# Two stacked transformer blocks on one core: loads ordered by need, the last expert's sums joined to the residual, identity products ahead of three waits

## The chip, the cores and the metric

The kernel runs on one core of one Trainium2 chip. The time is device microseconds (us) of one launch, from the first to the last instruction and what lies around them; lower is better. It was timed in three runs before the change: 2445.85 us median, 2442.1 to 2447.5.

The engines are TensorE (PE; its weight loads are shown apart as PEld), VectorE (DVE), ScalarE (ACT), GpSimd (POOL) and SyncE (SP, which here only issues transfers). Everything is float32.

## What is computed

256 tokens of width 1024 go through two blocks of two layers each. The inner recurrences are left out here; the stages are what matters.

```python
def first_block(x, ...):                        # DEPTH = 2
    for l in range(DEPTH):
        x = layer_norm(ALPHA * x + 0.5 * swiglu(x, ffn1_w13[l], ffn1_w2[l]), ln_g[l, 0], ln_b[l, 0])
        m = mixer(x, w_in[l], ...)
        x = layer_norm(ALPHA * x + m, ln_g[l, 1], ln_b[l, 1])
        x = layer_norm(ALPHA * x + 0.5 * swiglu(x, ffn2_w13[l], ffn2_w2[l]), ln_g[l, 2], ln_b[l, 2])
    return x

def second_block(x, c, ...):
    c_act = jax.nn.silu(c)
    for layer in range(DEPTH):
        mod = c_act @ ada_w[layer] + ada_b[layer]
        sh_m, sc_m, gt_m, sh_f, sc_f, gt_f = [...]          # six rows of 1024
        h = modulate(rms_norm(x, norm_mix_g[layer]), sh_m, sc_m)
        x = x + gt_m * hybrid_mixer(h, w_in[layer], ...)
        h = modulate(rms_norm(x, norm_ffn_g[layer]), sh_f, sc_f)
        if layer % 2 == 0:
            f = swiglu_2(h, ffn_w1[0], ffn_w3[0], ffn_w2[0])
        else:
            f = moe_swiglu(h, router_w[0], moe_w1[0], moe_w3[0], moe_w2[0])   # 8 experts, top 2
        x = x + gt_f * f
    return rms_norm(x, final_g)
```

`moe_swiglu` sums the experts' outputs over e with the token's gate: `y = y + gates[..., e:e+1] * swiglu_2(...)`.

## The kernel before

**Weights as a stream.** All weights come as 515 units of at most 128 x 2048 float32 (1 MB) in the order in which TensorE uses them (`unit_plan`). SyncE loads unit n into one of four `raw` slots as soon as the unit four places before has been split. ScalarE copies it in a rounded form to `w_hi` (`split_hi`, L1034), VectorE subtracts to get the rest `w_lo` (`split_lo`, L1421), and each product is three TensorE products: hi by hi, lo by hi, hi by lo (`product`, L427 to L429). There are four split slots too, so the split of unit n waits until TensorE has used unit n-4 (`unit_used`).

**Tokens in two tiles of 128.** Products need x transposed: `turn_tokens` (L532) transposes four 128 x 128 pieces into one PSUM bank against the identity matrix `ident`, ScalarE writes `xt_hi` (L1087), VectorE `xt_lo` (L1494). A feed-forward (`feed_forward_pe`) runs 11 turns: products "up" of two units into bank 0 (tile 0) and bank 1 (tile 1), silu on ScalarE, `hidden` on VectorE, four transposes of it (L463), and the products "down" of one unit a turn later.

**The order** is written out by hand, one program per engine; `emit` only matches the waits. An engine works its own list strictly in order, so an instruction that waits holds up all that stands behind it.

**The start.** SyncE issues x in two halves by tile, then `ident`, then units 0 to 3 (L397, L398, L410). GpSimd issues `cols`, `causal`, `c_row`, `masks` and two layer norm rows with nothing ahead of them (L2115). TensorE waits for x and `ident` together (`first_loaded`), then makes 16 transposes. The first feed-forward takes tile 0 through units 0 and 1, then tile 1 through the same.

**The second block** (`second_block_pe`) begins in each layer with four groups of four transposes: two halves of the modulated row y for each tile, each group behind its own wait on VectorE (L1784 writes what it waits for). Then come the 24 products of the small unit "tail" (256 columns each), whose result `low` ScalarE takes at L1280, and from there on the units of the mixer. `keep_on(bank, n)` (L440 to L443) issues n products of `ident` by itself, 128 columns, into a bank that nobody reads. It is called once, in front of the router's second tile, with n = 20.

**The experts.** Expert e has 11 turns as in a feed-forward, on the tokens gathered for it. In the last expert only one tile of them is filled. In the next expert's turn 0 VectorE adds the expert before into `total` (`sh` and `sc`, `sum_dve`, L2011). After the last expert come the sum, the product with `gt`, the residual, the root mean square norm (`rms_act` L1227, L1229; `rms_dve` L1770, L1772) and the result (L2109).

Of the kernel before, what the change touches and what calls it, by code (L numbers as in the profile page):

```python
# [20 lines left out]
DEPTH = 2  # L21
# [180 lines left out]
def build(nc, w, out):  # L202

    with ExitStack() as ctx:
# [136 lines left out]
        first_loaded, consts_loaded, out_written = sem("first_loaded"), sem("consts_loaded"), sem("out_written")  # L341
# [103 lines left out]
        def feed_forward_pe(f, x_in, between, first_tile=None):  # L445
# [37 lines left out]
            for tile in range(TILES):  # L483
                yield from claim(tile)
# [620 lines left out]
        def constants_act():  # L1105
            act.wait_ge(*(yield const_v, "bounds"))
# [116 lines left out]
        def rms_act(key, tile, after=None):  # L1223
# [3 lines left out]
            act.activation(y[:, tile, :], x[:, tile, :], ACT.Square, accum_out=mine).then_inc(*mod_a.did((key, "square", tile)))  # L1227
# [118 lines left out]
        def experts_act():  # L1346
            for r in range(4):
                gather_act(0, r, 4 + r)
            for x_of in range(EXPERTS):
# [18 lines left out]
                for tile in range(TILES):  # L1368
                    for half in range(2):
                        act.activation(out_hi[:, tile, half * N:(half + 1) * N], banks[4 + 2 * tile + half][:, :],  # L1370
                                       ACT.Copy).then_inc(out_hi_made, 1)

        def scalar_engine():
            for tile in range(TILES):
                for half in range(2):
                    yield from turned_hi(norm_a, (norm_p, ("x", tile, half)), 4 * half, tile, 2 * tile + half,
                                         ("x", "hi", tile, half))
            for l in range(DEPTH):
                if l == 0:
                    split_hi(4)  # L1380
                    act.wait_ge(consts_loaded, 64)
                    act.activation(c_row[:, :], c_row[:, :], ACT.Silu).then_inc(*const_a.did("c"))
# [25 lines left out]
            for tile in range(TILES):  # L1408
                yield from rms_act(("end", 0), tile)
# [157 lines left out]
        def constants_dve():  # L1567
# [768 lines left out]
```

## Time and profile before

| | us |
|---|---|
| median of three runs | 2445.85 |
| lowest, highest | 2442.1, 2447.5 |
| the profiled execution's own time | 2449.15 |
| its span, first to last instruction | 2447.7 |
| TensorE busy | 2338.4 (96%) |
| VectorE busy | 1884.0 (77%) |
| ScalarE busy | 1412.9 (58%) |

The granted TensorE clock is a mean of 0.986. It has two levels, 1.0 (2.4 GHz) and 0.5 (1.2 GHz), and the rows below show where it is at 0.5. In the first 24 us the clock column reads 1.00 although the products run at half pace, since the records of it begin later; there the pitch of the products tells it.

In a timeline a row is: start, duration, engine, line, operation, output<-inputs, shapes, count, and in brackets the engine's idle time before it and what ended it. A row with x4 is four instructions and its duration is of all four. Matmuls overlap, so pitch and not duration is their cost.

### The profile page before, as it was taken

How to read it: one execution, taken by the hardware profiler on the slowest of the kernel's cores; microseconds unless marked ns; L12 is line 12 of the kernel's file. 1: busy time of each engine (PE TensorE's matmuls, PEld its weight loads, DVE VectorE, ACT ScalarE, POOL GpSimd, SP SyncE). 2: the span in 40 equal slices, each digit the busy share in tenths (PEclk: the TensorE clock that was granted, in tenths of full speed). 3: DMA queues.
4: the chain of work that ended last, by engine and by line, in shares of the span. 5: the costliest groups of instructions: out<-in, count | busy, mean ns of one | idle time of the engine just before them, and what ended most of it. 6: DMA issues, size and time to landing. Idle time of an engine off the chain costs nothing.

```text
span 2447.7 us, 27693 instructions
## 1 busy us (share of the span) xinstructions
PE 2338.4 (96%) x11280; PEld 1942.0 (79%) x11280; DVE 1884.0 (77%) x1907; ACT 1412.9 (58%) x1428; POOL 98.3 (4%) x110
## 2 busy tenths in 40 slices
PE   7999999999999999998999989999999999999997
PEld 6888887887888887886888868877878777787775
DVE  6767857676667767676875457789999998999897
ACT  5445754444444754443654436577777777777775
POOL 0000400000000310001100000000000000000000
PEclk9999999999999999999999999999999999999999
DMA  9665446666664455764455544378989898999994
GB/s 369 259 242 186 153 160 271 274 242 230 258 269 164 178 174 190 315 266 159 162 176 205 183 156 163 136 293 326 339 325 355 329 330 300 328 342 330 340 335 182
DMA packets 84769, 611.50 MB, mean 250 GB/s; under 512 B 9568, under 2 KB 9760, under 8 KB 14864
## 3 DMA queue, kind: packets, MB, share of 16 engines
q1 hardware_dynamic: 79488, 591.50, 65.6%
q0 software_dynamic: 5136, 17.92, 2.3%
q8 instruction: 109, 1.79, 0.3%
q14 instruction: 36, 0.29, 0.0%
HBM read 608.29 MB, written 1.10 MB: 249 GB/s over the span
## 4 chain that ended last, share of the span: by engine, by line
PE 67%; DVE 19%; ACT 6%; DMA 6%; issue 2%; POOL 0%; SPq 0%; DVEq 0%; ACTq 0%
PE bank L427 21%; PE bank L429 20%; PE bank L428 20%; DVE w_lo L1421 9%; DMA raw<-in_moe_up 5%; ACT w_hi L1034 3%; PE bank L574 1%; PE bank L463 1%; DVE hidden L2025 1%; PE bank L918 1%; DVE xt_lo L1494 1%; DVE out_lo L1999 1%; DVE ht_lo L2034 1%; PE bank L891 1%; PE bank L893 1%
## 5 line engine op out<-in xcount | busy, mean ns | idle before, releaser
L1421 DVE TENSOR_TENSOR w_lo<-raw,w_hi 128x2048 fp32r<-128x2048 f32 x515 | 1174.6, 2288 | 312.1 <-ACT w_hi L1034 308.7
L1034 ACT ACTIVATE w_hi<-raw 128x2048 fp32r<-128x2048 f32 x515 | 982.8, 1912 | 287.2 <-PE bank L429 245.6
L427 PE MATMUL bank<-w_hi,xt_hi 128*128 128x512 f32 x1744 | 694.4, 398 | 9.8 <-DVE w_lo L1421 5.3
L429 PE MATMUL bank<-w_hi,xt_lo 128*128 128x512 f32 x1744 | 682.6, 391 | 0.0
L428 PE MATMUL bank<-w_lo,xt_hi 128*128 128x512 f32 x1744 | 682.2, 391 | 0.0
L427 PEld LDWEIGHTS bank<-w_hi,xt_hi 128*128 128x128 f32 x1744 | 329.5, 189 | 76.5 <-DVE xt_lo L1494 6.6
L429 PEld LDWEIGHTS bank<-w_hi,xt_lo 128*128 128x128 f32 x1744 | 329.0, 189 | 70.8
L428 PEld LDWEIGHTS bank<-w_lo,xt_hi 128*128 128x128 f32 x1744 | 329.6, 189 | 64.2
L427 PE MATMUL bank<-w_hi,ht_hi 128*128 128x512 f32 x792 | 310.2, 392 | 13.2 <-DVE ht_lo L1449 7.8
L429 PE MATMUL bank<-w_hi,ht_lo 128*128 128x512 f32 x792 | 308.8, 390 | 0.0
L428 PE MATMUL bank<-w_lo,ht_hi 128*128 128x512 f32 x792 | 308.3, 389 | 0.0
L427 PEld LDWEIGHTS bank<-w_hi,ht_hi 128*128 128x128 f32 x792 | 148.7, 188 | 46.7 <-DVE ht_lo L1449 8.9
L429 PEld LDWEIGHTS bank<-w_hi,ht_lo 128*128 128x128 f32 x792 | 148.6, 188 | 31.5
L428 PEld LDWEIGHTS bank<-w_lo,ht_hi 128*128 128x128 f32 x792 | 148.7, 188 | 30.7
L427 PE MATMUL bank<-w_hi,xe_hi 128*128 128x512 f32 x352 | 141.5, 402 | 0.0
L1048 ACT ACTIVATE hidden<-bank 128x256 f32<-128x256 f32 x110 | 42.1, 384 | 169.8 <-PE bank L429 169.8
L429 PE MATMUL bank<-w_hi,xe_lo 128*128 128x512 f32 x352 | 138.9, 395 | 0.0
L428 PE MATMUL bank<-w_lo,xe_hi 128*128 128x512 f32 x352 | 138.9, 394 | 0.0
L1068 ACT ACTIVATE ht_hi<-bank 128x512 fp32r<-128x512 f32 x50 | 29.9, 598 | 173.4 <-PE bank L463 173.4
L1428 DVE SCALAR_TENSOR_TENSOR ada_w<-ada_w,c_row 128x1024 f32<-128x1024 f32 x96 | 116.9, 1218 | 0.0
L1470 DVE TENSOR_TENSOR ht_lo<-bank,ht_hi 128x512 fp32r<-128x512 f32 x50 | 34.6, 692 | 95.7 <-ACT ht_hi L1068 95.7
L427 PE MATMUL bank<-xt_hi,w_hi 128*128 128x256 f32 x336 | 98.1, 292 | 3.0 <-DVE xt_lo L1494 3.0
(335 smaller groups left out, 2260.2 us busy)
## 6 DMA issues: line engine op xcount, KB each, us to landing
raw<-in_moe_up SPq DMA_DIRECT2D x176, 1024.0 KB, 6.7
raw<-in_ffn_up SPq DMA_DIRECT2D x88, 1024.0 KB, 8.6
raw<-in_moe_down SPq DMA_DIRECT2D x88, 1024.0 KB, 6.9
raw<-in_mix_in SPq DMA_DIRECT2D x60, 1024.0 KB, 5.0
ada_w<-in_ada SPq DMA_DIRECT2D x32, 1536.0 KB, 6.5
raw<-in_ffn_down SPq DMA_DIRECT2D x44, 1024.0 KB, 6.4
raw<-in_dense_up SPq DMA_DIRECT2D x22, 1024.0 KB, 5.0
raw<-in_mix_out SPq DMA_DIRECT2D x16, 1024.0 KB, 5.0
```

The source lines that it names most:

```text
L427: pe.matmul(dst, hi_l, hi_r, start=start, stop=False, skip_group_check=skip)
L428: pe.matmul(dst, hi_l, lo_r, start=False, stop=False, skip_group_check=skip)
L429: return pe.matmul(dst, lo_l, hi_r, start=False, stop=stop, skip_group_check=skip)
L463: last = pe.transpose(banks[2][:, k * SEQ + tile * P:k * SEQ + (tile + 1) * P], hidden[:, tile, k * P:(k + 1) * P], ident[:, :])
L574: last = pe.matmul(banks[2 + tile][:, h * P:(h + 1) * P], k_of(h)[:, cut], q_of(h)[:, cut], start=True, stop=True)
L891: pe.matmul(banks[b][:, k * SEQ:(k + 1) * SEQ], h_hi[:, tile, cut], to_slot[:, tile, :], start=tile == 0, stop=False)
L1034: act.activation(hi_unit(n), raw_unit(n), ACT.Copy).then_inc(hi_made, 1)
L1048: act.activation(silu_a[:, tile, :], banks[tile][:, 0:FF_CHUNK], ACT.Silu).then_inc(silu_made, 1)
L1068: act.activation(ht_hi[:, :, :], bank_rows(2), ACT.Copy).then_inc(ht_hi_made, 1)
L1421: dve.tensor_tensor(lo_unit(n), raw_unit(n), hi_unit(n).bitcast(F32), ALU.subtract).then_inc(lo_made, 1)
L1428: dve.scalar_tensor_tensor(part, part, 1.0, c_row[:, :], ALU.mult, ALU.mult, accum_out=mods[:, at:at + 1]).then_inc(ada_used, 1)
L1470: dve.tensor_tensor(ht_lo[:, :, :], bank_rows(2), ht_hi[:, :, :].bitcast(F32), ALU.subtract).then_inc(ht_lo_made, 1)
```

## The change

1. **First loads.** SyncE issues `ident` first, then x of tile 0, unit 0, x of tile 1, units 1 to 3. Each has its own semaphore (`ident_loaded`, `x_loaded[tile]`). TensorE runs 8 identity products after `ident`, transposes tile 0, runs 8 more, transposes tile 1, runs 6 more. ScalarE and VectorE split unit 0 between the two tiles. The first feed-forward's turn 0 now takes both tiles through unit 0, then both through unit 1.
2. **Small loads.** GpSimd waits for unit 0 before `cols` and `causal`, for unit 2 before `c_row`, for unit 12 before `masks` and for unit 20 before the layer norm rows. What reads them moves back: silu of `c_row` and the memset of `ones_col` into `constants_act` and `constants_dve`, the cast of `masks` to the end of the latter.
3. **Last expert.** In turns 2 to 9 of the last expert VectorE runs `early_sum_dve`, one 128 x 512 operation a turn: it multiplies `total` by `gt` and adds it to x. The last `sum_dve` then takes bank times gate times `gt` and adds it to x, by halves. ScalarE loads the root's table ahead (`ready_the_root`), and the final norm goes by tile.
4. **Identity products.** `keep_on(2, 24)` in front of the waits of the second block: both tiles in layer 0, tile 1 in layer 1.

```diff
         def sync_engine():
-            for tile in range(TILES):
-                sp.dma_start(x[:, tile, :], w["x"][tile]).then_inc(first_loaded, 16)
-            sp.dma_start(ident[:, :], w["ident"]).then_inc(first_loaded, 16)
+            sp.dma_start(ident[:, :], w["ident"]).then_inc(ident_loaded, 16)
+            sp.dma_start(x[:, 0, :], w["x"][0]).then_inc(x_loaded[0], 16)
             for n, (src, _) in enumerate(stream):
+                if n == 1:
+                    sp.dma_start(x[:, 1, :], w["x"][1]).then_inc(x_loaded[1], 16)
...
+            if f == 0:
                 for u in range(2):
-                    pe.wait_ge(*(yield x_in(tile, u)))
-                    up(0, tile, u)
-                if tile == 0:
-                    yield from between()
+                    for tile in range(TILES):
+                        if u == 0:
+                            yield from claim(tile)
+                        pe.wait_ge(*(yield x_in(tile, u)))
+                        up(0, tile, u)
...
         def second_block_pe(l):
             for tile in range(TILES):
+                if l == 0 or tile:
+                    keep_on(2, 24)
...
         def tensor_engine():
-            pe.wait_ge(first_loaded, 16 * (TILES + 1))
-            for tile in range(TILES):
+            pe.wait_ge(ident_loaded, 16)
+            for tile in range(TILES):
+                keep_on(7, 8)
+                pe.wait_ge(x_loaded[tile], 16)
                 for half in range(2):
                     turn_tokens(x, range(4 * half, 4 * half + 4), tile, 2 * tile + half).then_inc(
                         *norm_p.did(("x", tile, half)))
+            keep_on(7, 6)
...
                     if x_of == 0:
                         dve.tensor_scalar(dst, bank[:, :], gate, None, ALU.mult).then_inc(summed, 1)
+                    elif x_of == EXPERTS - 1:
+                        dve.scalar_tensor_tensor(dst, bank[:, :], gate, gt[:, half * N:(half + 1) * N],
+                                                 ALU.mult, ALU.mult).then_inc(summed, 1)
+                        dve.wait_ge(summed, 4 * x_of + 2 * tile + half + 1)
+                        dve.tensor_tensor(x[:, tile, half * N:(half + 1) * N], x[:, tile, half * N:(half + 1) * N], dst,
+                                          ALU.add).then_inc(*mod_v.did((("end", 0), "x", tile) if half else None))
...
+        def early_sum_dve(i):
+
+            tile, half, step_of = i // 4, i // 2 % 2, i % 2
+            cut = slice(half * N, (half + 1) * N)
+            part = total[tile][:, cut]
+            if step_of == 0:
+                dve.wait_ge(gt_loaded, 16 * 2 * DEPTH)
+                dve.wait_ge(summed, 4 * (EXPERTS - 1))
+                dve.tensor_tensor(part, part, gt[:, cut], ALU.mult).then_inc(*mod_v.did())
+            else:
+                dve.wait_ge(*mod_v.last())
+                dve.tensor_tensor(x[:, tile, cut], x[:, tile, cut], part, ALU.add).then_inc(*mod_v.did())
...
+                    if x_of == EXPERTS - 1 and 2 <= j < FF_TURNS - 1:
+                        early_sum_dve(j - 2)
...
-            for tile in range(TILES):
-                dve.tensor_tensor(y[:, tile, :], total[tile][:, :], gt[:, :], ALU.mult).then_inc(*mod_v.did())
+            dve.wait_ge(gain_loaded, 16)
+            for tile in range(TILES):
+                yield from rms_dve(("end", 0), tile)
                 dve.wait_ge(*mod_v.last())
-                dve.tensor_tensor(x[:, tile, :], x[:, tile, :], y[:, tile, :], ALU.add).then_inc(
-                    *mod_v.did((("end", 0), "x", tile)))
-            for tile in range(TILES):
-                yield from rms_dve(("end", 0), tile)
...
         def gpsimd_engine():
+            pool.wait_ge(raw_loaded[0], 16)
             load(cols[:, :], w["cols"], consts_loaded)
             load(causal[:, :], w["causal"], consts_loaded)
+            pool.wait_ge(raw_loaded[2], 16)
             load(c_row[:, :], w["c"].partition_broadcast(P), consts_loaded)
-            load(masks_f, w["masks"], consts_loaded)
+            pool.wait_ge(raw_loaded[0], 16 * 4)
+            load(masks_f, w["masks"], masks_loaded)
+            pool.wait_ge(raw_loaded[0], 16 * 6)
```

**Where instructions moved.** Three places show it. First, ScalarE at the start, before and after: `xt_hi` is the transposed x, `w_hi` the split of units 0 to 3.

```order
L1087 ACTIVATE xt_hi<-bank 128x4x128 [waits norm_p] x4
L1034 ACTIVATE w_hi<-raw 128x2048 [waits raw_loaded_0]
L1034 ACTIVATE w_hi<-raw 128x2048 [waits raw_loaded_1]
L1034 ACTIVATE w_hi<-raw 128x2048 [waits raw_loaded_2]
L1034 ACTIVATE w_hi<-raw 128x2048 [waits raw_loaded_3]
```

```order
L1103 ACTIVATE xt_hi<-bank 128x4x128 [waits norm_p] x2
L1050 ACTIVATE w_hi<-raw 128x2048 [waits raw_loaded_0]
L1103 ACTIVATE xt_hi<-bank 128x4x128 [waits norm_p] x2
L1050 ACTIVATE w_hi<-raw 128x2048 [waits raw_loaded_1]
L1050 ACTIVATE w_hi<-raw 128x2048 [waits raw_loaded_2]
L1050 ACTIVATE w_hi<-raw 128x2048 [waits raw_loaded_3]
```

Unit 0 is now split behind two of the four copies of x, not behind all four; VectorE's list has the same shape. Second, TensorE at the top of the second block's layer 0, before and after, between the last product of a feed-forward and the tail unit (`bank<-ident` alone is an identity product, `bank<-ident,y` a transpose).

```order
L429 MATMUL bank<-w_hi,ht_lo 128x512
L532 MATMUL bank<-ident,y 128x128 [waits mod_v]
L532 MATMUL bank<-ident,y 128x128 x3
L532 MATMUL bank<-ident,y 128x128 [waits mod_v]
L532 MATMUL bank<-ident,y 128x128 x3
L532 MATMUL bank<-ident,y 128x128 [waits mod_v]
```

```order
L446 MATMUL bank<-ident 128x128 x24
L543 MATMUL bank<-ident,y 128x128 [waits mod_v]
L543 MATMUL bank<-ident,y 128x128 x3
L543 MATMUL bank<-ident,y 128x128 [waits mod_v]
L543 MATMUL bank<-ident,y 128x128 x3
L446 MATMUL bank<-ident 128x128 x24
L543 MATMUL bank<-ident,y 128x128 [waits mod_v]
```

Each block of 24 stands ahead of a tile's first wait; nothing stands ahead of the second half's wait or of the tail's. Third, VectorE at the end, before and after.

```order
L2011 SCALAR_TENSOR_TENSOR sh<-bank,gates,sh 128x512 [waits scattered] x2
L2011 SCALAR_TENSOR_TENSOR sc<-bank,gates,sc 128x512 [waits scattered] x2
L2100 TENSOR_TENSOR y<-sh,gt 128x1024 [waits gt_loaded,summed]
L2102 TENSOR_TENSOR x<-x,y 128x1024 [waits mod_v]
L2100 TENSOR_TENSOR y<-sc,gt 128x1024
L2102 TENSOR_TENSOR x<-x,y 128x1024 [waits mod_v]
```

```order
L2034 SCALAR_TENSOR_TENSOR sh<-bank,gates,gt 128x512 [waits scattered]
L2037 TENSOR_TENSOR x<-x,sh 128x512 [waits summed]
L2034 SCALAR_TENSOR_TENSOR sh<-bank,gates,gt 128x512 [waits scattered]
L2037 TENSOR_TENSOR x<-x,sh 128x512 [waits summed]
L2034 SCALAR_TENSOR_TENSOR sc<-bank,gates,gt 128x512 [waits scattered]
L2037 TENSOR_TENSOR x<-x,sc 128x512 [waits summed]
L2034 SCALAR_TENSOR_TENSOR sc<-bank,gates,gt 128x512 [waits scattered]
L2037 TENSOR_TENSOR x<-x,sc 128x512 [waits summed]
```

Four operations of 1024 elements behind the sums became four of 512 among them; eight of 512 stand in the last expert's turns.

## Rows read from the trace of the kernel before

**Rows 1.** The page's chain of work that ended last: shares of the span by engine.
```profile
PE 67%; DVE 19%; ACT 6%; DMA 6%; issue 2%; POOL 0%; SPq 0%; DVEq 0%; ACTq 0%
```

**Rows 2.** Timeline of the start, 0 to 16 us.
```profile
0.74 0.86 SPq L397 DMA_DIRECT2D x<-in_x  x2
...
6.73 3.67 PE L532 MATMUL bank<-ident,x 128*128 128x128 f32 x16 [6.73 <-DMA ident<-in_ident]
7.88 0.60 ACT L1087 ACTIVATE xt_hi<-bank 128x512 fp32r<-128x512 f32 x1 [5.86 <-PE bank L532]
...
11.28 1.91 ACT L1034 ACTIVATE w_hi<-raw 128x2048 fp32r<-128x2048 f32 x1 [0.24 <-DMA raw<-in_ffn_up]
...
15.73 0.76 PE L427 MATMUL bank<-w_hi,xt_hi 128*128 128x512 f32 x1 [5.32 <-DVE w_lo L1421]
```

**Rows 3.** Issues to landing in 0 to 45 us: KB, median us; then bytes in 4 to 6 us.
```profile
x<-in_x SPq DMA_DIRECT2D x2, 512.0 KB, 4.4
...
ident<-in_ident SPq DMA_DIRECT2D x1, 64.0 KB, 5.0
```
```profile
4.00:6.00 2.00, 1.00 1.07 402
```

**Rows 4.** TensorE by stretch at the start: length, busy (instructions), clock, DMA share, GB/s.
```profile
15.70:21.40 5.70, 5.67 (x13) 1.00 1.01 418
21.70:29.60 7.90, 7.90 (x35) 1.00 1.02 431
```

**Rows 5.** Second block, layer 0: timeline of its waits, then TensorE by stretch.
```profile
1153.95 1.12 PE L532 MATMUL bank<-ident,y 128*128 128x128 f32 x4 [4.91 <-DVE y L1784]
...
1155.46 1.11 PE L532 MATMUL bank<-ident,y 128*128 128x128 f32 x4 [0.39 <-DVE y L1784]
...
1159.78 1.06 ACT L1087 ACTIVATE xt_hi<-bank 128x512 fp32r<-128x512 f32 x2
...
1161.59 1.11 PE L532 MATMUL bank<-ident,y 128*128 128x128 f32 x4 [5.01 <-DVE y L1784]
...
1163.10 2.47 DVE L1494 TENSOR_TENSOR xt_lo<-bank,xt_hi 128x512 fp32r<-128x512 f32 x4
```
```profile
1149.10:1151.40 2.30, 0.00 (x0) 1.00 0.45 175
...
1165.70:1171.80 6.10, 6.08 (x28) 0.50 0.85 287
```

**Rows 6.** The same in layer 1.
```profile
1466.41 1.11 PE L532 MATMUL bank<-ident,y 128*128 128x128 f32 x4 [5.22 <-DVE y L1784]
...
1467.92 1.11 PE L532 MATMUL bank<-ident,y 128*128 128x128 f32 x4 [0.40 <-DVE y L1784]
```
```profile
1470.50:1475.60 5.10, 5.06 (x24) 0.50 0.78 251
```

**Rows 7.** The clock elsewhere, TensorE by stretch; then its identity products before the router.
```profile
595.10:597.10 2.00, 0.00 (x0) 1.00 0.90 250
...
598.50:601.70 3.20, 3.20 (x9) 0.50 0.98 392
...
908.80:912.00 3.20, 1.98 (x18) 1.00 0.99 402
```
```profile
1574.70:1578.00 3.30, 3.30 (x18) 0.50 0.60 212
1578.10:1580.10 2.00, 2.00 (x19) 1.00 0.71 268
```

**Rows 8.** VectorE and TensorE in one turn of the last expert, busy as before.
```profile
2366.51:2375.06 8.55, 8.14 (x7) 1.00 0.97 355
```

**Rows 9.** The end: VectorE's operations on the chain.
```profile
2432.77 1.40 DVE L2011 SCALAR_TENSOR_TENSOR sh<-bank,gates,sh 128x512 f32<-128x512 f32 x2
...
2435.52 1.23 DVE L2100 TENSOR_TENSOR y<-sh,gt 128x1024 f32<-128x1024 f32 x1
...
2442.47 2.48 DVE L2109 SCALAR_TENSOR_TENSOR y<-x,rstd,final_row 128x1024 f32<-128x1024 f32 x2
```

More of the change, by code:

```diff
@@ L340, in build @@
         raw_loaded = [sem(f"raw_loaded_{i}") for i in range(RAW_SLOTS)]
-        first_loaded, consts_loaded, out_written = sem("first_loaded"), sem("consts_loaded"), sem("out_written")
+        x_loaded, ident_loaded = [sem(f"x_loaded_{i}") for i in range(TILES)], sem("ident_loaded")
+        consts_loaded, out_written = sem("consts_loaded"), sem("out_written")
+        masks_loaded = sem("masks_loaded")
         ln_loaded, mix_loaded, slots_loaded = sem("ln_loaded"), sem("mix_loaded"), sem("slots_loaded")
@@ L481, in down @@
                     last.then_inc(down_done, 1)
-            for tile in range(TILES):
-                yield from claim(tile)
+            if f == 0:
                 for u in range(2):
-                    pe.wait_ge(*(yield x_in(tile, u)))
-                    up(0, tile, u)
-                if tile == 0:
-                    yield from between()
+                    for tile in range(TILES):
[5 more added lines that the diff above has]
+                for tile in range(TILES):
+                    yield from claim(tile)
+                    for u in range(2):
+                        pe.wait_ge(*(yield x_in(tile, u)))
+                        up(0, tile, u)
+                    if tile == 0:
+                        yield from between()
             for j in range(FF_LAST):
@@ L1105, in constants_act @@
         def constants_act():
+            act.wait_ge(consts_loaded, 48)
+            act.activation(c_row[:, :], c_row[:, :], ACT.Silu).then_inc(*const_a.did("c"))
             act.wait_ge(*(yield const_v, "bounds"))
@@ L1221, in mixer_1_act, with rms_act @@
             yield from norm_hi_act(("b", l), 1, (6, 7))
-        def rms_act(key, tile, after=None):
+        def rms_act(key, tile, after=None, squares=None):
             mine = rstd[:, tile:tile + 1]
             act.wait_ge(*(yield after or (mod_v, (key, "x", tile))))
-            act.activation(y[:, tile, :], x[:, tile, :], ACT.Square, accum_out=mine).then_inc(*mod_a.did((key, "square", tile)))
+            act.activation(y[:, tile, :] if squares is None else squares, x[:, tile, :], ACT.Square, accum_out=mine).then_inc(*mod_a.did((key, "square", tile)))
             act.wait_ge(*(yield mod_v, (key, "var", tile)))
@@ L1371, in experts_act @@
                                        ACT.Copy).then_inc(out_hi_made, 1)
+            ready_the_root()
         def scalar_engine():
@@ L1377, in scalar_engine @@
                                          ("x", "hi", tile, half))
+                split_hi(tile + 1)
             for l in range(DEPTH):
@@ L1408, in scalar_engine @@
             for tile in range(TILES):
-                yield from rms_act(("end", 0), tile)
+                yield from rms_act(("end", 0), tile, squares=total[tile][:, :])
         lo_to = [0]
@@ L1567, in constants_dve @@
         def constants_dve():
+            dve.wait_ge(consts_loaded, 48)
+            dve.memset(ones_col[:, :], 1.0).then_inc(*const_v.did("one"))
             L = lambda i: lb[:, i, :]
@@ L1605, in constants_dve @@
             did(dve.tensor_scalar(R(0), R(0), RG_C, None, ALU.mult))
+            yield
+            dve.wait_ge(masks_loaded, 16)
+            dve.tensor_copy(flat(masks), masks_f).then_inc(*const_v.did("masks"))
         def take_scores(own, index, chain_p, chain_v, what):
@@ L2052, in vector_engine @@
                                          ("x", "lo", tile, half))
-            dve.wait_ge(first_loaded, 16 * (TILES + 1))
+                split_lo(tile + 1)
+            split_lo(3)
             yield from scale_x(("x", 1, 1))
             split_lo(4)
-            dve.wait_ge(consts_loaded, 64)
-            dve.memset(ones_col[:, :], 1.0).then_inc(*const_v.did("one"))
-            dve.tensor_copy(flat(masks), masks_f).then_inc(*const_v.did("masks"))
             for l in range(DEPTH):
@@ L2096, in vector_engine @@
             yield from experts_dve()
-            dve.wait_ge(summed, 4 * EXPERTS)
-            dve.wait_ge(gt_loaded, 16 * 2 * DEPTH)
-            for tile in range(TILES):
-                dve.tensor_tensor(y[:, tile, :], total[tile][:, :], gt[:, :], ALU.mult).then_inc(*mod_v.did())
-                dve.wait_ge(*mod_v.last())
-                dve.tensor_tensor(x[:, tile, :], x[:, tile, :], y[:, tile, :], ALU.add).then_inc(
-                    *mod_v.did((("end", 0), "x", tile)))
+            dve.wait_ge(gain_loaded, 16)
             for tile in range(TILES):
                 yield from rms_dve(("end", 0), tile)
-            dve.wait_ge(gain_loaded, 16)
-            dve.wait_ge(*mod_v.last())
-            for tile in range(TILES):
+                dve.wait_ge(*mod_v.last())
                 dve.scalar_tensor_tensor(y[:, tile, :], x[:, tile, :], rstd[:, tile:tile + 1], final_row[:, :],
```

3 lines of the change are left out of this document (1 added, 2 removed).

## Prediction

> **What bounds the kernel now.** I read the chain of the whole span first: two thirds of it are TensorE, and only 6% are waits for transfers [rows 1]. TensorE is busy 96% of the span, so the change can win only where it is not busy, or busy at half clock. I then read the three places that the edits touch.
>
> At the start, the timeline shows TensorE's first transpose at 6.73 and its first real product at 15.73 [rows 2]; turn 0's 48 products end at 29.60 [rows 4]. The wait is a chain of one after the other: unit 0 lands at 11.3, ScalarE splits it, VectorE takes the rest. From split to product is 15.73 - 11.28 = 4.45. Transfers run at 402 GB/s meanwhile [rows 3], so order decides who waits. The first 13 products take 5.7 us, a pitch near 0.43; the next 35 take 7.9 us, 0.226 [rows 4]. That is the half clock and the full one.
>
> In the second block TensorE waits for VectorE's rows. The clock is still at 0.50 for 6.1 us of uninterrupted products from 1165.7 [rows 5]. In layer 1 it is 5.1 us from 1470.5 [rows 6].
>
> At the end the last sums begin at 2432.77 and the last result ends at 2442.47 + 2.48 = 2444.95 [rows 9]; what follows is the output's transfer.
>
> **The start, costed.** x of 512 KB lands 4.4 us after its issue, `ident` behind it 5.0 us [rows 3]. Alone and first, `ident` saves the 1.3 us that 512 KB take at 402 GB/s: 4.4 - 1.3 + 0.2 = 3.3 us after 0.74, so it lands near 4.0; the bound above is 0.74 + 5.0 = 5.7. x of tile 0 is behind it at 5.5, unit 0 (1 MB, 2.6 us) at 8.1, x of tile 1 at 9.4, unit 1 near 12.5 with the small loads.
>
> An identity product of float32 is two records: the router's stretch has 0.217 us a record at half clock (18 with overlap in 3.3 us) and 0.11 at full [rows 7]. A transpose is one record: 16 took 3.67 us [rows 2]. So 8 products are 16 x 0.217 = 3.5 us, from 4.0 to 7.5. They delay the transposes of tile 0, whose x is there at 5.5: the 2 us are the price of this edit. Eight transposes end at 9.2; the copies to `xt_hi` follow 1.15 us behind the first of each four [rows 2], the second ends near 10.0, and ScalarE splits unit 0 there, which landed at 8.1. If the clock has risen by then, it is 9.3. Now 11.28. VectorE has only two copies ahead of its half, and the first product comes 4.45 later: 13.8 to 14.45. TensorE is busy with 60 records from 4.0 on until 12.3 to 13.9, uninterrupted for longer than any half-clock stretch of products in the rows (6.1, [rows 5]), so I take the clock as full at the first product. 48 x 0.227 = 10.9 gives an end at 24.7 to 25.35, now 29.60: 4.25 to 4.9 gained. Unit 1 is split by 18.0 and needed at 19.9, because the new order takes both tiles through unit 0. I take 4.6. With `ident` at 5.7 it is 2.9; with it at 3.4, 5.2.
>
> The small loads leave GpSimd's queue later, which takes them out of units 1 to 3; nothing waits for them before turn 1, and there they sit behind 11 us of products. If a transfer were late there, up to its wait would return. The silu of `c_row` and the cast move under the same products. All this I cost at nothing.
>
> **The second block, costed.** A block of 24 is 48 x 0.11 = 5.3 us at full clock, 10.4 at half. Layer 0, tile 0: from 1149.1 to 1154.4, where the row is ready at 1153.95, and ScalarE takes those transposes only at 1159.78: no cost. Tile 1: from the end of the transposes issued at 1155.46, about 1155.9, to 1161.2, ready at 1161.59: no cost [rows 5]. Behind that nothing fills TensorE: it waits 0.4, then 1.1, then 2.2 us until VectorE's four `xt_lo` end at 1165.57, with 0.9 us of transposes between. The start of the tail is thus not moved. It gains only if the clock is still full. The rows show that a fall comes easily: it fell at 598.4, shortly after 2.0 idle us, and rose only after 3.2 us of uninterrupted work; it held at 908.8, where 16 transposes and 1.2 idle us make up most of the stretch [rows 7]. 3.7 idle us in 4.5 are worse than either. So I expect it to fall around the tail's start and to rise after 3.2 to 6.1 us of products. The gain is 0 at worst and half of 6.1, 3.1, at best; with the shortest rise it is (6.1 - 3.4) / 2 = 1.4. I take 0.9.
>
> Layer 1: the block stands only before tile 1, from 1461.2 (1466.41 less its wait of 5.22) to 1466.5; the row is ready at 1466.41 [rows 6]. Idle behind it are 0, 1.1 and 1.6 us, a shorter hole. The last four transposes are on the path here, and at full clock they take 0.5 us less. Bounds: 0 and 2.6 + 0.5 = 3.1. It is nearer to the row that held, so I take 1.9. Behind the tail TensorE has hardly a wait of its own in either layer, so what is won stays.
>
> **The Trainium skill against a row.** The stretch 908.8 to 912.0 has 16 transposes and two products, and its clock stays at 1.00 [rows 7]. The Trainium skill, "TensorE: Matmul & The Clock Gate", section "Part 4: PE-mode transpose", says that transposes do not engage the full clock, since they do not count as busy work. By the row the transposes help to keep it; by the page they would not, and the start and layer 1 would stay at half clock. That is the second rival below.
>
> **The last expert, costed.** A turn is 8.55 us, in which TensorE has no gap and VectorE is busy 8.14 [rows 8]. An added operation of 512 elements is half of 1.23 [rows 9], 0.62. Idle are 0.41, and another 0.2 lie in splits drawn out by waiting. So eight turns grow by 0 to 8 x 0.21 = 1.7; if nothing absorbed it, 5.0. TensorE has units ahead, so I take 0.3.
>
> **The end, costed.** Now 4 sums (2.75), 4 x 1.23, then two norms and two results of 1.24. After: four pairs, each a sum of 0.69, an addition of 0.62 and 0.15 for the wait between them, 2432.8 + 5.9 = 2438.7 [rows 9]. ScalarE's square of tile 0 is done by then and the root's table, 1.28 us, is loaded already. Variance, root, reciprocal take 0.7; result 0 ends at 2440.65; the same small steps for tile 1 and its result of 1.24 end at 2442.6 (0.7 is an estimate for three small steps). That is 2.35 earlier; 1.7 if ScalarE's second square comes late. I take 2.3.
>
> **Sum.** 4.6 + 0.9 + 1.9 - 0.3 + 2.3 = 9.4. Against the profiled execution, 2449.15 - 9.4 = 2439.75. That execution is 3.3 above the median of the runs, and its half-clock stretches at the start and in layer 0 are near the long end of those that I saw, so about 0.6 of the gain is its bad luck. Against the median: 2445.85 - 8.8 = **2437.0**.
>
> **Rivals.**
> - *Full clock through both tails.* For it: the hole in layer 1 is short. Against: the hole in layer 0. 2.2 and 1.2 more: 2433.6.
> - *Transposes do not count for the clock, so it stays low at the start.* Then 60 records take 13 us, from 4.0 to 17.0, the first product is 1.3 later than now, and the clock rises about 3 us earlier in turn 0. The start gains 0.8, layer 1 nothing: 2.8 of 8.8 are left with the end and the rest, 2443.0. Against it: 3.3 us of identity products were followed by a rise at 1578.1 [rows 7]. For it: 3.67 us of transposes at the start were not.
> - *The added operations are on the path in the last expert.* Splits come later, `hidden` with them, and the transposes wait. All 5.0 instead of 0.3: 2441.7.
> - *Slower.* The identity products in front of tile 1 run at half clock. It is decided by the clock at 1155.9 and 1461.2. Behind a block that fell to half in the middle of tile 0's products (ending at 1157.3), tile 1's takes 10.4 us to about 1169.7, 8.1 late; in layer 1 it ends at 1471.6, 5.2 late. 13.3 lost, the start's 0.8 and the end's 2.0 kept: 2456.3. Against it, again: the router's identity products raised the clock themselves.
>
> **Chances.** Forecast 0.62, full clock 0.13, cold start 0.12, VectorE on the path 0.08, slower 0.05. Less than 0.2%, 4.9 us, can hardly be told from no change. The forecast and the full clock lie beyond that but for three hundredths; of the cold start and the VectorE case four in ten do. That gives faster 0.80, same 0.15, slower 0.05. The bounds of the unknown costs (start 2.9 to 5.2, tails 0 to 6.2) reach from 2432 to 2442, which takes in most of the third and fourth case.
>
> **What would show it.** The first transpose near 7.5, the first product near 14.2 at a pitch of 0.23, and turn 0 ending near 25. The clock column at 1.00 up to about 1164 and 1468, and the length of the half-clock stretch behind. Turns of the last expert at 8.6. Result 1 ending about 10 us after the last sums begin, and the span 2.8 later. I am wrong if the first product runs at 0.43, if a block of 24 takes 10 us, or if the turns grow by more than 0.2.

## The result, and the profile after

The changed kernel takes 2431.48 us (median of 5 runs, 2423.18 to 2435.13) against 2447.49 for the kernel before (5 runs, 2442.1 to 2450.11): a ratio of 0.9935, interval 0.9921 to 0.9948. That is 15.9 us less, 12.7 to 19.3, where I had forecast 8.8 less. Timed again beside other kernels (e7_after_again, below) it came out at 0.9945, 0.9930 to 0.9960, 13.5 us less. So the sign was right, and between 5 and 7 us of gain are missing from my sum.

The profiled execution took 2435.13 us, its span 2433.8, against 2449.15 and 2447.7. The page after, beside the chain of [rows 1]:

```profile
PE 2351.0 (97%) x11468; PEld 1957.0 (80%) x11468; DVE 1885.6 (77%) x1915; ACT 1412.9 (58%) x1429; POOL 98.2 (4%) x110
...
PE 68%; DVE 20%; ACT 6%; DMA 5%; issue 2%; POOL 0%; DVEq 0%; ACTq 0%
```

TensorE is busy 12.6 us more and the whole is 13.9 us shorter: the added work stands in old gaps, as meant. Now the same places as in [rows 2], [rows 5], [rows 6] and [rows 9].

The start, timeline after:

```profile
2.66 3.79 PE L446 MATMUL bank<-ident 128*128 128x128 f32 x16 [2.66 <-DMA ident<-in_ident]
...
6.24 1.33 PE L543 MATMUL bank<-ident,x 128*128 128x128 f32 x8
...
7.41 1.95 PE L446 MATMUL bank<-ident 128*128 128x128 f32 x16
...
8.14 1.91 ACT L1050 ACTIVATE w_hi<-raw 128x2048 fp32r<-128x2048 f32 x1
...
11.35 1.92 ACT L1050 ACTIVATE w_hi<-raw 128x2048 fp32r<-128x2048 f32 x1 [0.32 <-DMA raw<-in_ffn_up]
...
12.52 0.47 PE L430 MATMUL bank<-w_hi,xt_hi 128*128 128x512 f32 x1 [0.95 <-DVE w_lo L1439]
...
24.62 0.65 PE L466 MATMUL bank<-ident,hidden 128*128 128x128 f32 x4 [0.94 <-DVE hidden L1461]
```

`ident` is there at 2.66, the first product starts at 12.52 and not at 15.73, and it runs at full clock: the second block of 8 identity products takes 1.95 us where the first took 3.79. Turn 0's products are 5.92 us earlier at their end than before (the 21st product on, matched by its number in both traces), 5.33 in the second profile of this kernel. Part of that is the luck of the one profile of the kernel before. Nine other kernels below start as it does or differ only in the small loads, and their turn 0 is 0.5 to 1.5 us ahead of it, 0.9 in the mean.

The second block after, TensorE by stretch (length, busy, clock, DMA share, GB/s): the last product of a feed-forward to the two blocks, the tail unit of layer 0, then layer 1 before and in its tail unit.

```profile
1143.00:1150.00 7.00, 6.38 (x57) 1.00 0.02 5
1150.00:1157.00 7.00, 5.41 (x45) 1.00 0.38 87
1158.30:1163.90 5.60, 5.56 (x26) 0.50 0.74 279
1459.00:1464.20 5.20, 2.52 (x20) 1.00 0.77 239
1464.30:1467.70 3.40, 3.40 (x19) 0.50 0.73 245
```

The clock now holds through both waits and falls only around the tail units. In layer 0 the whole tail unit still runs at half clock, as in [rows 5]; in layer 1 it is half for 3.4 us and no longer for 5.1 [rows 6].

The end after, VectorE and ScalarE in the timeline:

```profile
2421.86 0.74 DVE L2034 SCALAR_TENSOR_TENSOR sh<-bank,gates,gt 128x512 f32<-128x512 f32 x1
...
2426.80 0.69 DVE L2037 TENSOR_TENSOR x<-x,sc 128x512 f32<-128x512 f32 x1
...
2427.70 1.04 ACT L1245 ACTIVATE sc<-x 128x1024 f32<-128x1024 f32 x1
...
2429.84 1.28 DVE L2143 SCALAR_TENSOR_TENSOR y<-x,rstd,final_row 128x1024 f32<-128x1024 f32 x1
```

From the start of the last sums to the end of result 1 it is 2431.12 - 2421.86 = 9.3 us, where it was 2444.95 - 2432.77 = 12.2 [rows 9].

**What the sum had left out** stands in the stage of the experts, which the change hardly touches. There the kernel before shows this (timeline, TensorE, expert 4 counted from 0; line 918 transposes `hidden` in turn 0, right behind a branch):

```profile
2016.70 0.39 PE L952 MATMUL bank<-out_lo,from_slot 128*128 128x512 f32 x1
2018.73 0.30 PE L918 MATMUL bank<-ident,hidden 128*128 128x128 f32 x1 [1.64 <-issue]
2023.02 0.48 PE L918 MATMUL bank<-ident,hidden 128*128 128x128 f32 x1 [3.98 <-issue]
```

"issue" means that TensorE waited for nothing that the profile shows. It waits 1.6 us behind the branch, makes one transpose, and waits 4.0 more. From within that wait on the clock is at half for 6.8 us. From the 8,060th to the 8,180th product (those of `product`, counted in each trace; 1989 to 2030 us here) the kernel before takes 7.7 us more than the quickest of the first six kernels profiled, the changed kernel 1.1 more. That is the size of what I missed.

### The profile page after: what moved, and what is told of

The parts are those of the page before. It is cut to its first block, busy times and chain, and to the rows that moved or that the text cites. A ratio compares the mean times of both kernels' runs of the same rounds, so it can differ in the third digit from the quotient of the medians.

```text
span 2433.8 us, 28080 instructions
## 1 busy us (share of the span) xinstructions
PE 2351.0 (97%) x11468; PEld 1957.0 (80%) x11468; DVE 1885.6 (77%) x1915; ACT 1412.9 (58%) x1429; POOL 98.2 (4%) x110
## 4 chain that ended last, share of the span: by engine, by line
PE 68%; DVE 20%; ACT 6%; DMA 5%; issue 2%; POOL 0%; DVEq 0%; ACTq 0%
PE bank L430 21%; PE bank L432 21%; PE bank L431 21%; DVE w_lo L1439 9%; DMA raw<-in_moe_up 4%; ACT w_hi L1050 3%; PE bank L585 1%; PE bank L466 1%; DVE hidden L2067 1%; PE bank L931 1%; DVE xt_lo L1512 1%; DVE ht_lo L2076 1%; DVE out_lo L2022 1%; PE bank L904 1%; PE bank L906 1%
```

## Experiments

Each kernel was timed in turn with the kernel before. Ratios are to that one, and 0.001 is 2.4 us. "Before" had 11 to 35 runs, the others 5 to 12.

### Each part alone

The four parts of the change as the section on it numbers them, each put into the kernel before by itself.

> Only part 1 of the change (order of the first loads, identity products and both tiles through unit 0 at the start). Parts add: the trace after gives the start 5.9 us (offset of the products after turn 0), so 5.9 below the kernel before, 2441.5 against 2447.5. Rival, the parts prop each other up (the small loads at time 0 delay units 0 to 3): first product later than 12.5 and a gain of 3 to 4.5. Rival, an early start is worth more than its own offset (the missing 5 to 6 us come from here): 9 or more below.

> Only part 2 (small loads by their need). Parts add: 0 to 1 below before, since the first split waits for unit 0 behind x, and little else changes. Rival, the small loads in front of units 0 to 3 are where the surplus comes from: 2 to 5 below.

> Only part 3 (sums joined to the residual, norm by tile). Parts add: the end from the start of the last sums to the end is 3.0 shorter in the trace after, so 3.0 below before, less at most 0.5 for longer turns of the last expert. Rival, the eight early operations delay the last expert by more: 0 to 1.5 below. Rival, the surplus is here: 5 or more below.

> Only part 4 (identity products in the second block). Parts add: layer 0 0.2 and layer 1 1.0 in the trace after, so 1.2 below before. Rival, the identity products also spare later falls of the clock (1574 to 1595 and 2021 to 2028 in before), where the surplus comes from: 4 or more below and fewer half-clock stretches behind 1480.

| | ratio | interval | us |
|---|---|---|---|
| e1_start | 0.9990 | 0.9979 to 1.0000 | -2.4 |
| e2_small | 0.9989 | 0.9979 to 0.9999 | -2.7 |
| e3_end | 0.9986 | 0.9977 to 0.9995 | -3.4 |
| e4_tails | 0.9966 | 0.9954 to 0.9978 | -8.3 |

The four add up to 16.8, but not as I had shared them out. Part 4 has half of all, though its own trace shows only 3.6 us of gain in both tails. The start, forecast as the largest, is nearly nothing alone. Its trace says why: ScalarE's split of unit 1, and TensorE's transposes at the end of turn 0, in e1_start:

```profile
15.38 1.92 ACT L1047 ACTIVATE w_hi<-raw 128x2048 fp32r<-128x2048 f32 x1 [2.02 <-DMA raw<-in_ffn_up]
...
27.49 0.75 DVE L1457 TENSOR_TENSOR hidden<-bank,hidden 128x256 f32<-128x256 f32 x2
28.29 0.73 PE L465 MATMUL bank<-ident,hidden 128*128 128x128 f32 x4 [2.80 <-DVE hidden L1457]
```

With the small loads at time 0, unit 1 lands 4.0 us later than in the changed kernel (15.38 against 11.35). So VectorE's splits end late, the cast of `masks` (0.75 us) also stands in front of `hidden`, and TensorE waits 2.8 us for it, after which the clock falls for 3.4 us. Products were 4.7 us early at the 21st, 2.25 at the 49th, 0.6 at the 101st, 0.4 at 500 us, where kernels with the old start and no part 1 show 0.3 to 1.4 against the same profile. So the rival holds in which parts 1 and 2 need each other, and it went further than expected: nothing of the start is left.

e4_tails differs from the kernel before in the stage of the experts too: its wait of 4 us at expert 4 was gone. Nothing that e4_tails executes there differs. But its TensorE code is 288 instructions longer ahead of the experts. A product of `ident` is 4 instructions: the changed kernel's page counts 188 matmuls and 188 weight loads more for 94 products. That page also counts 110 "instruction" packets in queue q8, and each is 16,384 bytes. I took 256 instructions for one packet by dividing 1.80 MB by the page's 28,080 instructions, which is 64 bytes each; but that count is of all engines and leaves out branches. A count that doesn't mix engines gives the same: ahead of 1590 us, where the experts' branches begin, 253 matmuls and weight loads of TensorE lie on average between the start of one packet and the next in the kernel before, 252 in the changed one. So q8 carries TensorE's code. The next runs test whether the place of the code in the packets matters.

### Instructions that are never executed

Every expert has at most 128 tokens, so the body for more is never entered. There I put products that no run executes; they only move what lies behind.

```diff
                 with pe.If(branch_on(x_of)):
+                    if x_of == 0:
+                        keep_on(2, 72)
                     expert_up_pe(x_of, 0, True)
```

> The kernel before with 72 identity products (as many as part 4 adds) in a branch of expert 0 that is never taken (all experts have at most 128 tokens): nothing more is executed, but all of TensorE's code behind lies as far back as in e4_tails. Theory, where code lies decides the waits behind the experts' branches: 3 to 6 below before (half or more of e4_tails' 8), and TensorE's long waits after branches as in e4_tails (near 2.1 and 2.6 at experts 5 and 6, counted from 0) in place of 4.0 at expert 4 (at 2023). Rival, code's place does nothing and e4_tails owes its whole gain to the clock: within 1.5 of before, a wait near 4.0 at 2023 still there.

> The same with 94 products, as many as parts 1 and 4 add together, so TensorE's experts' code lies as in the changed kernel. Theory of the code's place: 3 to 8 below before, with the longest waits after branches as in the changed kernel (3.2 at expert 2, 2.8 at expert 5). Rival: within 1.5 of before.

> The changed kernel once more, for its time against the kernel before in the same company as the others, and for a second profile. Both theories: 14 to 19 below before. The start's offset is fixed by order: products after turn 0 again 5.9 early. Layer 0's tail has either 2.7 (clock full) or 0.2 (clock fallen) of gain, by the luck of the moment; the place of code says that the long waits after branches stand at the same experts as in the first profile of this kernel (2 and 5).

> The changed kernel without part 4, with 72 identity products in the branch never taken, so that the experts' code lies as in the changed kernel. What is left out is the clock's part of part 4 alone: theory, 1.5 to 4 slower than the changed kernel (0.2 to 2.7 in layer 0, 0.9 in layer 1), so 11 to 15 below before. Rival, all of part 4's 8 us is the clock's: 8 slower than the changed kernel, 8 to 10 below before.

| | ratio | interval | us |
|---|---|---|---|
| e5_pad72 | 0.9984 | 0.9975 to 0.9993 | -3.9 |
| e6_pad94 | 0.9978 | 0.9969 to 0.9986 | -5.4 |
| e7_after_again | 0.9945 | 0.9930 to 0.9960 | -13.5 |
| e8_no_tails | 0.9954 | 0.9939 to 0.9970 | -11.3 |

A kernel that does nothing else than the one before is 5.4 us quicker, 3.4 to 7.6. At expert 4 in e6_pad94 (timeline, TensorE):

```profile
2015.58 0.39 PE L952 MATMUL bank<-out_lo,from_slot 128*128 128x512 f32 x1
2017.37 0.41 PE L918 MATMUL bank<-ident,hidden 128*128 128x128 f32 x2 [1.40 <-issue]
2017.54 0.48 PE L427 MATMUL bank<-w_hi,xt_hi 128*128 128x512 f32 x1
```

The 1.4 us behind the branch stay, the 4 us are gone, and so is the fall of the clock. The detail of my expectation was wrong in part. Longer waits directly at the branch do not stand at the same experts in two profiles of one place of the code. The changed kernel had them at experts 2 and 5 (3.21 and 2.77), its second profile at 1 and 5 (2.04 and 1.85), e6_pad94 at 3 and 5 (2.30 and 2.00), e8_no_tails nowhere above 1.5. A second wait, some products behind the branch, is fixed by the place: the 4 us at expert 4, and in e4_tails and e5_pad72, which share a place, 2.06 and 2.33 us at the same product of expert 5. So e5_pad72 keeps a part of what e6_pad94 is rid of, which agrees with its smaller gain, though the intervals overlap. What part 4 is worth beside its place: e4_tails less e5_pad72 is 8.3 - 3.9 = 4.4 us, and e8_no_tails against e7_after_again 2.2, with intervals that overlap.

### Bringing the wait back, and the parts in the same place

> The changed kernel with 34 more identity products in the branch never taken. Code comes in packets of 16,384 bytes (110 of them, 1.80 MB for 28,080 instructions, so 64 bytes each and 256 in a packet); a product is 4 instructions, so 94 + 34 = 128 products are two packets exactly and the experts' code stands in its packets as in the kernel before. Theory, the place within a packet decides: a wait of about 4.0 us returns behind expert 4's branches (near 2008) and the kernel is 3 to 6 slower than the changed one, 2435 to 2438 where that is 2432. Rival, only the distance as such or chance: within 2 of the changed kernel, long waits anywhere.

> The changed kernel with two more blocks in each layer of the second block: 4 identity products before tile 1's second half, 7 before the tail unit, and 42 in the branch never taken so that the experts' code keeps its place in its packets (64 products, one packet). Theory, the half clock in the tails comes from the holes behind tile 1's block (0.9 and 2.0 us idle): both tails at full clock in the profile, 0.5 to 3 below the changed kernel. Rival, the clock falls by what lies elsewhere: half-clock stretches in the tails as before (6.8 and 3.4 us), no gain. Rival, the blocks come late and hold up the transposes: 0.5 to 1 slower.

> Parts 1 and 2 together, and 72 products never run, so TensorE's experts' code lies as in the changed kernel and in e6_pad94. Theory, the two parts need each other (alone the start kept 0.6 of its 4.7 us by 500 us): products after turn 0 5.3 to 5.9 early and still so at 500 us, 5 to 6 below e6_pad94, 10 to 11 below before. Rival, the start's gain is lost later on the way: 2 to 3 below e6_pad94.

> Part 4 alone, and 22 products never run, so TensorE's experts' code lies as in the changed kernel and in e6_pad94. Theory: 1 to 5 below e6_pad94 by the clock in the tails (layer 0 0.2 or 2.7, layer 1 0.8 to 2.2), 7 to 9 below before. Rival, all of e4_tails' 8 us are the clock's: 8 or more below e6_pad94.

e10_plug, the edit in `second_block_pe`:

```diff
                 for half in range(2):
+                    if tile and half:
+                        keep_on(2, 4)
                     pe.wait_ge(*(yield mod_v, ("h", l, tile, half)))
...
+            keep_on(2, 7)
             pe.wait_ge(lo_made, n + 1)
```

| | ratio | interval | us |
|---|---|---|---|
| e9_pad34 | 0.9956 | 0.9942 to 0.9970 | -10.8 |
| e10_plug | 0.9931 | 0.9918 to 0.9945 | -16.9 |
| e11_start_small | 0.9950 | 0.9937 to 0.9964 | -12.2 |
| e12_tails_place | 0.9968 | 0.9957 to 0.9979 | -7.8 |

The wait is back in e9_pad34, 3.99 us where it was 3.98 (timeline, TensorE, expert 4; then by stretch, with the clock after the busy time):

```profile
2009.84 0.30 PE L931 MATMUL bank<-ident,hidden 128*128 128x128 f32 x1 [1.42 <-issue]
2014.12 0.47 PE L931 MATMUL bank<-ident,hidden 128*128 128x128 f32 x1 [3.99 <-issue]
```
```profile
2014.10:2019.30 5.20, 5.18 (x13) 0.50 0.10 41
```

Kernels whose experts' code stands as in the one before show it each time: 3.98, 4.06 (e2_small), 4.04 (e3_end), 3.99. e9_pad34 is 2.7 to 5.1 us slower than the changed kernel by that one's two ratios, where 3 to 6 was expected; the intervals overlap, so it is the trace that shows the return and not the time.

e10_plug fills the two holes behind tile 1's block. TensorE by stretch, layer 0's tail unit and layer 1's:

```profile
1157.80:1163.50 5.70, 5.30 (x44) 1.00 0.58 218
1455.00:1466.00 11.00, 10.73 (x93) 1.00 0.78 210
```

Both run at full clock, and from the last feed-forward product to behind the tail it is 2.7 and 2.4 us shorter than before. But the changed kernel gets as much in its second profile (2.7 and 2.4) without the filling, and 0.2 and 0.9 in its first. So this one profile agrees with the theory that the holes let the clock fall, and doesn't show it. The total, 1.0 to 3.4 us below the changed kernel's two ratios, is inside their intervals, and the granted clock over all runs is hardly higher (0.993 to 0.995 in e10_plug, 0.992 to 0.995 in the changed kernel).

On one place of the code, e6_pad94's: parts 1 and 2 together are 6.8 us (12.2 less 5.4). Their trace is 5.7 ahead of the kernel before after turn 0 and 5.5 at 500 us, and 4.2 and 4.1 ahead of e6_pad94's. Part 4 is 2.4. The rival for part 4 (8 or more) is out, that for the start (2 to 3) at the edge of what the intervals allow. Part 3 can be read here too, since e8_no_tails is e11_start_small with part 3: 11.3 against 12.2, so no gain at all, with intervals that overlap widely.

### Where in a packet

> The kernel before with 11 products (44 instructions) in the branch never taken. Counted from the order of TensorE's instructions, the code from one expert's branches to the next's is 2,772 instructions, 10 packets of 256 and 212, so each expert's entry stands 44 earlier in its packet than the one before it. Theory, a wait of about 4 us comes where an entry has the place that expert 4's has in the kernel before: 44 more instructions bring expert 5 there, so 4.0 us near 2128, none at expert 4, the same time as before within 2. Rival, only expert 4 or only total length matters: 4.0 at expert 4 again, or none.

> 31 products (124 instructions): by the count, expert 1's entry has the bad place (three experts before expert 4 at 44 each is 132, less than a packet of 256 by 124). Theory: about 4 us near 1709, none behind at 2020, the same time as before within 2. The changed kernel stands only 4 instructions from here (120) and had no such wait, so the rival, with as much behind it: no long wait, 3 to 6 below before as e6_pad94.

> 4 products (16 instructions): expert 4's entry stands 16 further on in its packet. If the bad place is wider than 16 instructions on this side, 4 us near 2023 again and the same time as before; if not, no long wait and 3 to 6 below before.

| | ratio | interval | us | longest wait behind a branch |
|---|---|---|---|---|
| f1_pad11 | 1.0002 | 0.9993 to 1.0011 | +0.5 | 3.78, expert 5 |
| f2_pad31 | 0.9975 | 0.9962 to 0.9988 | -6.1 | 1.98, expert 5 |
| f3_pad4 | 0.9979 | 0.9968 to 0.9990 | -5.1 | 3.06, expert 1 |

f1_pad11 puts the wait where it was foretold (timeline, TensorE, expert 5), and gains nothing:

```profile
2123.24 0.41 PE L918 MATMUL bank<-ident,hidden 128*128 128x128 f32 x2 [1.49 <-issue]
2123.40 0.48 PE L427 MATMUL bank<-w_hi,xe_hi 128*128 128x512 f32 x1
2127.66 0.59 PE L428 MATMUL bank<-w_lo,xe_hi 128*128 128x512 f32 x1 [3.78 <-issue]
```

Two transposes and a product run here before the wait, one transpose in the kernel before: the entry stands a few instructions ahead of a boundary, and the boundary is what is waited at. Sixteen instructions further on (f3_pad4) expert 4's wait is 1.2 and the gain is there. f2_pad31 falls to its rival: by my count expert 1 should have waited 4 us and waited 1.9.

The traces of all kernels say why, and how wide the bad place is. e1_start has 22 products more than the kernel before, 88 instructions, so by the count expert 6 has the bad place, and it does wait (timeline, TensorE):

```profile
2232.06 0.41 PE L928 MATMUL bank<-ident,hidden 128*128 128x128 f32 x2 [1.20 <-issue]
...
2236.70 0.50 PE L430 MATMUL bank<-w_lo,xt_hi 128*128 128x512 f32 x1 [3.29 <-issue]
```

These are all second waits on "issue" of over 0.1 us behind the entries of experts 1 to 7, in all 17 profiles, by the number of transposes and products between the entry and it; the last column runs from the first transpose to the end of the wait:

| | expert | in between | second wait, us | in all, us |
|---|---|---|---|---|
| before, e2_small, e3_end, e9_pad34 | 4 | 1 | 3.98 to 4.06 | 4.3 to 4.4 |
| f1_pad11 | 5 | 3 | 3.78 | 4.4 |
| e1_start | 6 | 6 | 3.29 | 4.6 |
| e4_tails, e5_pad72 | 5 | 9 | 2.06, 2.33 | 4.1, 4.4 |
| e1_start | 1 | 11 | 0.69 | 5.2 |
| f3_pad4 | 5 | 17 | 0.49 | 4.4 |
| f2_pad31 | 2 | 18 | 0.32 | 4.4 |
| e10_plug, e12_tails_place | 2 | 20 | 0.17, 0.13 | 4.7 |

So the code behind a boundary is there some 4.4 us after the entry, and what TensorE can do meanwhile is taken off the wait. With 17 or more in between hardly anything is left. At 2 instructions for each transpose or product, these places fit entries that stand 48 to 49 instructions earlier from expert to expert (an estimate), not the 44 of my count. By that, f2_pad31 has expert 1's entry about a dozen instructions behind a boundary and not ahead of one, and its second wait stands at expert 2. f1_pad11 has one more, 1.10 us at expert 0 with 9 in between, where TensorE had first waited for VectorE. And the time of e1_start, with a second wait of its own, is not free of the place either.

One packet of code is fetched in just the wait of 3.98 us. Queues in the kernel before from 2019.0 to 2020.6, then from 2020.6 to 2022.0 (q8 is TensorE's code):

```profile
q1 hardware_dynamic: 92, 0.67, 115.7%
```
```profile
q1 hardware_dynamic: 53, 0.39, 78.0%
q8 instruction: 1, 0.02, 4.2%
```

The Trainium skill, "Runtime: NRT & Kernel Launch", section "Instruction fetch mechanics", has the mechanism: code is fetched ahead in blocks of 256 instructions, in sequence, and a taken branch to a block that is not there must fetch it first. The traces agree, with 0.9 to 1.7 us behind most branches (99 of 119 in 17 profiles). The same section of the Trainium skill calls the crossing of a block boundary mostly hidden. Here it was not, right behind a branch: 3.98 us, with one transpose to hide it.

## Why the prediction was off

- **"TensorE is busy 96% ... so the change can win only where it is not busy, or busy at half clock": true, and then read too narrowly.** I read the three places that the edits touch. TensorE's largest unexplained wait, 3.98 us at 2023.02, with a half-clock stretch of 6.8 behind it, was in the trace of before, and I asked of no instruction what its mere presence does to code behind it. The step that failed is that the sum has no term for the place of the code; it stood at nothing without a reason, and measures 5.4 us (3.4 to 7.6, e6_pad94). With it, 8.8 becomes 14.2, between the two measurements of 13.5 and 15.9. No rival named it; all of them were about work on the engines.
- **The terms that were named came out 1 us too high together.** By the traces, and net of what kernels without the part show by chance, they are 4.6 for the start, 0.9 and 1.0 for the tails, -1.8 and 3.0 for the last expert and the end: 7.7, where 8.8 was forecast. With the place of the code that is 13.1, just under the two measurements. The next points take them one by one.
- **The start: 4.6 forecast, 5.3 to 5.9 in six traces against the one profile of the kernel before, 5.5 in the mean.** That profile's start is 0.9 slower than the mean of nine others, so the gain is nearer to 4.6. The mechanism was right, with the full clock at the first product. That the size fits is in part luck: I put the landing of `ident` near 4.0, from the difference to x's 4.4, and it came at 2.66, with the first product at 12.5 to 13.1 and not at 13.8 to 14.45; but I also took the slow start of that profile as the rule. "All this I cost at nothing" was right for the small loads in this kernel, but it hid that the start hangs on them: without part 2 only 0.4 of it was left at 500 us (e1_start), which is chance, with it 5.5 (e11_start_small).
- **Layer 0's tail: 0.9 forecast, of two sorts in fact.** Over five profiles with part 4, the stretch from the last feed-forward product to behind the tail gained 0.2 to 0.3 us in three (the changed kernel, e9_pad34, e12_tails_place) and 2.7 in two (e7_after_again, e4_tails). The clock either falls in the hole or doesn't. Ten kernels without part 4 show 0.1 to 0.6 there by chance, 0.3 in the mean, so the 0.2 to 0.3 are nothing. The bounds of 0 and 3.1 held, and the mean of 1.25, or 0.9 net of chance, is my value; that is luck, as no single profile is near it.
- **Layer 1's tail: 1.9 forecast.** 0.9 in four of these profiles, 2.4 in one, so a mean of 1.2, or 1.0 net of the 0.2 that kernels without part 4 show. I had leaned on the row that held at 908.8 [rows 7], but in four of five the clock fell.
- **The last expert: 0.3 forecast, 1.8 measured.** From the 9,401st product to the last it is 78.0 us as a mean of 11 profiles without part 3 (77.5 to 79.0), and 79.8 of 6 with it (78.4 to 81.0). That is 0.23 a turn, beyond the 0.2 at which I had said I would be wrong. "TensorE has units ahead, so I take 0.3" failed: the 0.41 us that VectorE is idle in a turn [rows 8] did not take in an operation of 0.62, and the whole of my upper bound of 1.7 came. Most of it is seen where TensorE waits for `hidden` in this stretch: 0.3 us in all as a mean without part 3, 1.5 with it. VectorE in 68 us of the last expert (length, busy time and count, clock), in e3_end with the early operations and in e6_pad94 without:

```profile
2352.00:2420.00 68.00, 63.37 (x53) 1.00 0.83 303
```
```profile
2352.00:2420.00 68.00, 59.88 (x46) 1.00 0.79 294
```

- **The end: 2.3 forecast, 3.0 measured.** From the last product to the end of the span it is 18.4 to 18.7 us in every profile without part 3, and 15.4 in all six with it. A sum and its addition take 1.39 together, not 1.46, and the two norms overlap more. Part 3 nets about 1.2 from its traces, where I had 2.0; its runs alone gave 3.4, with 1.2 as the lower end, and on top of parts 1 and 2 (e8_no_tails against e11_start_small) nothing.
- **The rivals.** Full clock through both tails came once in these five profiles (e7_after_again). The cold start did not come: the second block of identity products was already at full pace. No run here separates what the transposes themselves do to the clock. The slower case did not come either; both blocks ran in 5.5 us.
- **The range.** 2432 to 2442 was built from the bounds of terms that I had. The first measurement lies 0.5 below it, the second 0.4 inside.

What stays open: the share of the small loads alone (2.7 measured; 1.0 in the trace after turn 0, as kernels without them show by chance), what part 3 is worth, whether e10_plug is better than the changed kernel, and whether the place of VectorE's and ScalarE's code matters, which no run moved by itself. Open too is what makes the waits of 1.9 to 3.7 us directly at a branch come at one expert in one run and at another in the next. They, with the falls of the clock that follow some of them, may be a part of the scatter of 3 to 16 us between runs of one kernel. Each wait and each fall was read from one profile of its kernel, two for the changed one.

## What to carry to other kernels

A change that adds instructions to an engine's list moves all code behind them, and where that engine branches, look for waits on "issue" behind the branches before and after, since they can be gained or lost by place alone. Before a gain is put down to an edit, run a kernel with as many instructions that are never executed: here that took 5 of 16 us away from the edit's credit, and showed that of one part's 8.3 us only 2.2 to 4.4 were its own. Before a gain is read from one profile, look how far profiles of unchanged stretches lie apart: here the start alone moved by up to 1.5 us. And two parts that meet in one queue must be costed together, as the early start and the late small loads.

## What the runs showed of the hardware

- TensorE waits 0.9 to 1.7 us behind most of the experts' branches (99 of 119), and up to 3.7 behind the others. Its code comes in packets of 16,384 bytes, some 256 instructions, fetched while the kernel runs (110 in the changed kernel).
- Where the entry behind the branch lies a few instructions ahead of a packet's boundary, TensorE waits a second time: 3.8 to 4.1 us with 1 to 3 transposes and products in between, 3.3 with 6, 2.1 and 2.3 with 9, 0.3 to 0.5 with 17 or 18, 0.1 to 0.2 or nothing with 20. From the entry to the end of that wait it is 4.1 to 4.6 us, once 5.2.
- Such a wait is followed by half clock: 6.8 us of it in the kernel before, in e2_small, in e9_pad34 and in f1_pad11, 3.4 in e3_end, e1_start and e5_pad72, none in e4_tails. Wait and clock together made that stretch of expert 4 5.9 to 7.8 us longer in four kernels than in the quickest.
- The same tail unit with the same 2 us of idle time in front ran at full clock in some profiles and at half in others; in the one profile with the idle time filled it ran at full clock.
